# A decoder layer on 8 cores: rv projections ahead of the partition sum, gate rows through DRAM, and new orders in the third and fourth step

**Trace summary.** How to read it: one execution, slowest core, us unless ns; L and a number is a source line. 1 busy time by engine, 2 the same in 40 slices (tenths; PEclk the granted TensorE clock), 3 DMA queues, 4 the chain that set the end, 5 groups by cost and what they waited for, 6 DMA issues and landing times.

```text
span 614.8 us, 12964 instructions; the slowest of 8 cores (611.1 to 614.8 us)
## 1 busy us (share of the span) xinstructions
PE 567.9 (92%) x3284; PEld 283.0 (46%) x3284; DVE 433.4 (71%) x1251; ACT 366.6 (60%) x828; POOL 304.0 (49%) x472
## 2 busy tenths in 40 slices
PE   0466998999999999999999999999999999999995
PEld 0323644544444444444444444444444444444442
DVE  2499545867789666966696776866686669777656
ACT  1621167674677676676667666767666666765343
POOL 2130672545455555655555455555565555544441
PEclk9977799999999999999999999999999999999999
DMA  7999999745556565466666656656555673443204
GB/s 147 280 227 197 161 191 217 216 119 150 129 144 154 97 138 153 132 154 154 156 139 140 159 131 144 123 141 144 141 138 151 154 155 105 120 120 103 70 18 172
DMA packets 105000, 90.47 MB, mean 147 GB/s; under 512 B 87648, under 2 KB 88032, under 8 KB 104672
## 3 DMA queue, kind: packets, MB, share of 16 engines
q1 hardware_dynamic: 101520, 77.05, 49.3%
q0 software_dynamic: 3408, 12.58, 12.9%
HBM read 64.19 MB, written 16.78 MB: 132 GB/s over the span
## 4 chain that ended last, share of the span: by engine, by line
PE 79%; DMA 6%; DVE 4%; issue 4%; ACT 3%; POOL 2%; SPq 1%; DVEq 0%; POOLq 0%; ACTq 0%
PE pr L435 24%; PE pq L435 16%; PE p L435 16%; PE pq L502 15%; DMA stage<-w_ada 3%; DMA xf<-x 2%; PE pr L460 1%; PE p L534 1%; PE p L480 1%; PE p L482 1%; PE p L489 1%; PE p L467 1%; DMA qkT<-qk 1%; SPq L206 1%; DVE w_out_sb L1120 1%
## 5 line engine op out<-in xcount | busy, mean ns | idle before, releaser
L435 PE MATMUL pr<-w_in_sb,hT 128*128 128x512 bf16 x736 | 170.9, 382 | 0.4 <-ACT vh L791 0.4
L435 PE MATMUL p<-w_in_sb,hT 128*128 128x512 bf16 x504 | 118.9, 379 | 0.0
L435 PE MATMUL pq<-w_in_sb,hT 128*128 128x512 bf16 x504 | 114.9, 380 | 0.0
L435 PEld LDWEIGHTS pr<-w_in_sb,hT 128*128 128x128 bf16 x736 | 71.9, 98 | 87.7 <-issue 7.5
L1066 DVE TENSOR_TENSOR tmpz<-pq,gp 128x512 f32<-128x512 f32 x58 | 39.8, 689 | 93.1 <-ACT junk L825 93.0
L502 PE MATMUL pq<-w_out_sb,yT 128*128 128x512 bf16 x464 | 105.0, 379 | 0.0
L770 ACT ACTIVATE hT<-hT,shT,gsT 128x128 bf16<-128x128 bf16 x200 | 79.6, 493 | 0.0
L791 ACT ACTIVATE vh<-pr,lnb,lnr 128x128 f32<-128x128 f32 x120 | 45.1, 457 | 50.6 <-POOL lnb L317 50.6
L435 PEld LDWEIGHTS pq<-w_in_sb,hT 128*128 128x128 bf16 x504 | 48.3, 98 | 52.8 <-issue 1.3
L825 ACT ACTIVATE junk<-pq 128x512 bf16<-128x512 f32 x58 | 34.7, 598 | 62.9 <-PE pq L502 62.7
L502 PEld LDWEIGHTS pq<-w_out_sb,yT 128*128 128x128 bf16 x464 | 45.3, 98 | 54.9 <-issue 1.1
(11 more groups left out here) (170 smaller groups left out, 857.3 us busy)
## 6 DMA issues: line engine op xcount, KB each, us to landing
xf<-x SPq DMA_DIRECT2D x32, 512.0 KB, 5.2
xb<-x SPq DMA_DIRECT2D x29, 512.0 KB, 3.5
out<-xb SPq DMA_DIRECT2D x29, 512.0 KB, 5.4
w_in_sb<-w_in POOLq DMA_DIRECT2D x10, 512.0 KB, 25.0
stage<-w_ada POOLq DMA_DIRECT2D x8, 512.0 KB, 14.3
stage<-w_gate POOLq DMA_DIRECT2D x2, 1024.0 KB, 26.0
xb<-w_qk SPq DMA_DIRECT2D x3, 512.0 KB, 20.9
gp<-w_qk SPq DMA_DIRECT2D x2, 512.0 KB, 31.0
```

Source lines behind the costliest of these rows:

```text
L435: ins = e.matmul(ps, lhsT=hT[c % 3][:, k, :], rhs=w_in[:, group, k, :], start=(k == 0), stop=(k == 7))
```

**Old kernel.**

- time, median of 3 runs: 617.1 us (616.38 to 619.09)
- profiled execution: 616.41 us; span of its slowest core 614.8 us
- busy: TensorE, VectorE, ScalarE, GpSimd: 567.9, 433.4, 366.6, 304.0 us
- chain that ended last: PE 79%, DMA 6%, DVE 4%, issue 4%, ACT 3%
- 40 to 60 us: PE busy 12.22, DVE 18.39; mean granted clock of TensorE 0.67; DMA share 1.03
- 60 to 75 us: PE busy 15.00, DVE 8.41; mean granted clock 0.67; DMA share 1.04
- 75 to 90 us: PE busy 13.94, DVE 8.72; mean granted clock 1.00; DMA share 1.04
- 120 to 140 us: PE busy 18.93 of 20.00, DVE 14.10; clock 1.00; DMA share 0.44
- 140 to 160 us: PE busy 19.76 of 20.00, DVE 14.92; clock 1.00; DMA share 0.54

**Computes.**

```python
h = rmsnorm(x, g_pre) * (1 + scale) + shift           # shift, scale, gate = split(silu(c) @ w_ada + b_ada)
gu, gv, gg, rq, rk, rv, rg = split(h @ w_in)          # 7 x 512 columns
# gMLP, per chunk of 128 positions and group of 128 columns
y_gmlp = gu * (tril(w_s) @ group_layernorm(gv) + b_s) * silu(gg)
# retention, 4 heads of 128, chunks of 128, state S carried from chunk to chunk
q, k = rotary(rq), rotary(rk) * 128 ** -0.5
o = (q @ k.T * decay_mask) @ rv + (q * q_decay) @ S   # then S = S * chunk_decay + (k * k_decay).T @ rv
y_ret = group_layernorm(o) * silu(rg)
out = x + gate * rmsnorm(concat(y_gmlp, y_ret) @ w_out, g_post)
```

**Patch.** The rv projections of chunks 0 to 2 are put ahead of the partition sum, in other PSUM banks; the sum, the first row's scores and the second transposition follow them. The gate's columns are laid out so that SyncE can store them as two rows in DRAM and load each back to all partitions (`gp`), at the start of its step s=4; the diagonals and their products go. In the steps s=3 and s=4 several operations of ScalarE, VectorE and GpSimd change places, and the first transposition of x in the loop (chunk 3) comes earlier on TensorE.

```diff
     cpk_d = dt_in("cpk", [128, C_N])
+    grow_d = nc.dram_tensor("gate_rows", [NB, D], F32, kind="Internal").ap()
...
-        b_v = lambda c: (p2, pq0, p5)[c] if c < N0 else p5
+        b_v = lambda c: (p4, p2, pq0)[c] if c < N0 else p5
...
@@ -255,6 +255,12 @@
             for s in range(N0, G - 1):
                 if XT <= s + 2 < G:
                     x_transpose(s + 2)
+                if s == 4:
+                    e.wait_ge(s_["dve_gT"], 2)
+                    e.dma_start(out=grow_d.rearrange("b (p k) -> p b k", k=8), in_=gT[:]).then_inc(d_["gs"], 16)
+                    e.wait_ge(d_["gs"], 16)
+                    for b in range(NB):
+                        load(gp[b][:], grow_d[b:b + 1, :].to_broadcast([128, D]), "gp")
                 if s + 5 < G:
                     front(s + 5)
...
             rs(4)
-            rs(5)
             for s in range(N0, G - 1):
                 g, c = s - 1, s - LO
                 lnr_(s)
+                if s == N0:
+                    rs(5)
                 ln(s)
-                if s + 3 < G:
-                    rs(s + 3)
-                rot(s)
-                gnr_(g)
+                if s == N0:
+                    gnr_(g)
+                    rot(s)
+                    rs(6)
+                else:
+                    if s + 3 < G:
+                        rs(s + 3)
+                    rot(s)
+                    gnr_(g)
                 if 0 <= c:
                     zr_(c)
                 yr(g)
...
 
-            first_q0k0()
+            e.wait_ge(d_["w_rv"], 32)
+            e.wait_ge(s_["dve_gs"], 16)
+            project(b_v(0), 0, O_RV, "pe_v")
             e.wait_ge(s_["dve_rot"], 1)
-            e.wait_ge(d_["w_rv"], 32)
-            project(b_v(0), 0, O_RV, "pe_v")
+            project(b_v(1), 1, O_RV, "pe_v")
+            qk_transpose(0)
             e.wait_ge(s_["dve_rot"], 2)
-            project(b_v(1), 1, O_RV, "pe_v")
-            e.wait_ge(s_["dve_s4"], 1)
-            e.matmul(p7[:, 16:24], lhsT=ones_f[:], rhs=qk0[:], start=True, stop=True).then_inc(s_["pe_s4"], 1)
-            qk_transpose(0)
-            e.wait_ge(s_["dve_rot"], 3)
             project(b_v(2), 2, O_RV, "pe_v")
             scores(0)
             kv(0)
-            e.wait_ge(s_["dve_vp"], 1)
+            first_q0k0()
+            e.wait_ge(s_["dve_msk"], 1)
+            qk_transpose(1)
+            e.wait_ge(s_["dve_vp"], 2)
             e.wait_ge(d_["w_gv"], 32)
             project(b_gv(0), 0, O_GV, "pe_gv")
+            e.wait_ge(s_["dve_s4"], 1)
+            e.matmul(p7[:, 16:24], lhsT=ones_f[:], rhs=qk0[:], start=True, stop=True).then_inc(s_["pe_s4"], 1)
+            scores(1)
             o_(0)
-            qk_transpose(1)
-            e.wait_ge(s_["dve_vp"], 2)
+            e.wait_ge(s_["dve_rot"], 3)
             project(b_gv(1), 1, O_GV, "pe_gv")
-            scores(1)
             e.wait_ge(s_["dve_T"], 1)
             kv(1)
             e.wait_ge(s_["dve_vp"], 3)
...
             project(b_gg(1), 1, O_GG, "pe_gg")
+            e.wait_ge(s_["dve_T"], 2)
+            x_transpose(3)
...
             project(b_u(1), 1, O_GU, "pe_u")
-            e.wait_ge(s_["dve_T"], 2)
-            x_transpose(3)
...
             qk_transpose(2)
-
-            def gate_rows(half, n):
-
-                e.wait_ge(s_["dve_diag"], n)
-                if half == 1:
-                    e.wait_ge(s_["dve_gp"], n - 1)
-                e.matmul(p6, lhsT=ones_f[:], rhs=diag[half], start=True, stop=True).then_inc(s_["pe_gb"], 1)
...
-                if s in (4, 8):
-                    e.wait_ge(s_["dve_yg"], s)
-                    gate_rows(0, s // 2 - 1)
...
                 project(b_rg(s), s, O_RG, "pe_rg")
-                if s in (4, 8):
-                    gate_rows(1, s // 2)
...
                     out(c)
-                if s in (4, 8):
-                    e.wait_ge(s_["dve_gp"], s // 2)
...
 
             def qkT_(g):
                 e.wait_ge(s_["pe_qkT"], min(g, NQ) + 1)
-                if g >= 1:
+                if g == 1:
+                    e.wait_ge(s_["pe_sc"], 1)
+                elif g > 1:
                     e.wait_ge(s_["pe_o"], g)
...
 
             sq(0)
+            xs(0)
             sq(1)
-            xs(0)
             sq(2)
             xs(1)
             xs(2)
...
             hT_half(3)
             yT_(0)
-            sq(4)
             yT_(1)
             qkT_(2)
+            sq(4)
             xs(4)
             sq(5)
             for s in range(N0, G - 1):
                 g, c = s - 1, s - LO
+                if s == N0:
+                    vh_(s)
                 if s + 2 < G:
                     xs(s + 2)
                 if s + 3 < G:
                     sq(s + 3)
                 if XT <= s + 1 < G:
                     hT_half(s + 1)
-                vh_(s)
+                if s > N0:
+                    vh_(s)
...
-                if n == 0:
-                    e.wait_ge(s_["dve_msk"], g + 1)
-                    e.wait_ge(s_["dve_s4"], 2)
-                    e.tensor_copy(out=msT[0:1, ::128], in_=s4[0:1, :, g // NCH]).then_inc(s_["dve_ms"], 1)
+                if n == 0 and g > 0:
+                    first_scores(g)
+
+            def first_scores(g):
+                e.wait_ge(s_["dve_msk"], g + 1)
+                e.wait_ge(s_["dve_s4"], 2)
+                e.tensor_copy(out=msT[0:1, ::128], in_=s4[0:1, :, g // NCH]).then_inc(s_["dve_ms"], 1)
...
             rot_sin(1)
-            e.wait_ge(s_["pe_q0"], 1)
-            e.tensor_copy(out=U[:], in_=p7[:, 0:8]).then_inc(s_["dve_q0"], 1)
-            e.wait_ge(s_["dve_q0"], 1)
-            e.tensor_tensor(out=qk0[:], in0=p7[:, 8:16], in1=U[:], op=ALU.mult).then_inc(s_["dve_s4"], 1)
             rot_cos(2)
             rot_sin(2)
-            e.wait_ge(s_["pe_s4"], 1)
-            e.tensor_tensor(out=s4[:], in0=p7[:, 16:24].rearrange("p (h b) -> p h b", b=NB),
-                            in1=cpk[:, C_GI:C_GI + 4].unsqueeze(2).to_broadcast([128, 4, NB]), op=ALU.mult).then_inc(s_["dve_s4"], 1)
             vp_(0)
             vp_(1)
             vp_(2)
             e.wait_ge(s_["dve_ws"], 1)
             mask(0)
             state(0)
+            e.wait_ge(s_["pe_q0"], 1)
+            e.tensor_copy(out=U[:], in_=p7[:, 0:8]).then_inc(s_["dve_q0"], 1)
+            e.wait_ge(s_["dve_q0"], 1)
+            e.tensor_tensor(out=qk0[:], in0=p7[:, 8:16], in1=U[:], op=ALU.mult).then_inc(s_["dve_s4"], 1)
+            e.wait_ge(s_["pe_s4"], 1)
+            e.tensor_tensor(out=s4[:], in0=p7[:, 16:24].rearrange("p (h b) -> p h b", b=NB),
+                            in1=cpk[:, C_GI:C_GI + 4].unsqueeze(2).to_broadcast([128, 4, NB]), op=ALU.mult).then_inc(s_["dve_s4"], 1)
+            first_scores(0)
...
             ug_yg(2)
-            rt(4)
-            rt(5)
-
-            def diagonals(b):
-                if b > 0:
-                    e.wait_ge(s_["pe_gb"], 2 * b)
-                for half in range(2):
-                    e.tensor_tensor(out=h4(diag[half]), in0=identf[:].unsqueeze(1).to_broadcast([128, 4, 128]),
-                                    in1=gT[:, half * 4:(half + 1) * 4, b].unsqueeze(2).to_broadcast([128, 4, 128]),
-                                    op=ALU.mult).then_inc(s_["dve_diag"], 1)
-
-            def gate_copy(b, half):
-                e.wait_ge(s_["pe_gb"], 2 * b + half + 1)
-                e.tensor_copy(out=gp[b][:, half * 512:(half + 1) * 512], in_=p6).then_inc(s_["dve_gp"], 1)
...
                     ug_yg(s - 1)
                 if s == 4:
...
-                    pg = pq[:, 0:16].rearrange("p (k b) -> p k b", b=NB)
...
+                    pg = pq[:, 0:16].rearrange("p (k b) -> p b k", b=NB)
+                    e.tensor_tensor(out=gT[:], in0=pg, in1=baT[:, 16:24].unsqueeze(1).to_broadcast([128, NB, 8]), op=ALU.add).then_inc(s_["dve_gT"], 1)
...
+                    e.tensor_tensor(out=gT[:], in0=gT[:], in1=gpostT.unsqueeze(1).to_broadcast([128, NB, 8]), op=ALU.mult).then_inc(s_["dve_gT"], 1)
                 mask(g)
-                if s == 4:
-                    diagonals(0)
+                if s == N0:
...
-                if s + 3 < G:
+                if s == N0:
+                    rt(5)
+                elif s + 3 < G:
...
-                if s == 6:
-                    diagonals(1)
-                if s in (4, 8):
-                    gate_copy(s // 4 - 1, 0)
-                    gate_copy(s // 4 - 1, 1)
+                if s == N0:
+                    rt(6)
                 if s % 4 == 3 and s // 4 + 1 < G // 4:
                     table(s // 4 + 1)
...
                     if c == 0:
-                        e.wait_ge(s_["dve_gp"], 2)
+                        e.wait_ge(d_["gp"], 16 * NB)
...
         w_ada=f(wa.transpose(3, 1, 0, 2, 4)).reshape(D, 2 * D),
-        w_gate=f(w_ada[:, 2 * D:].reshape(8, 128, D).transpose(1, 0, 2)).reshape(128, 8 * D),
...
```

(25 more changed lines are left out.)

**Estimate beforehand.** From about 58 us on TensorE was taken to set the time. 617.1 us less 9.6 plus a new stall of 5 gave 612.5; predicted 612.0 us, range 606.0 to 617.0.

**Effect.** The edit cost 1.5% of the run time.

The kernel became slower: 626.57 us median (625.72 to 627.35) against 617.22 (616.38 to 619.09), a ratio of 1.0149 with a 95% interval of 1.0131 to 1.0166. The profiled execution took 626.13 us. All times are of executions in the faster of the chip's two states; one execution of the third experiment, 700.03 us with the cores of one die at a mean granted clock of 0.85 to 0.86, is left out.

A forecast was written before the change was run, and what follows sets the result against it.

The forecast's parts named there:

- a gain of 9.6: On TensorE: 3 us at the front, 3.1 us from reordered waits, 3.5 us from four dropped products with ones.
- a new stall of 5: At scores of chunk 4: TensorE waits about 5 us for the transposition by DMA, behind the gate rows' transfers.
- The store's wait: In SyncE's order ahead of the fourth qkT transposition: waiting for the gate rows' store, some 2.5 us.
- The loads: In SyncE's queue ahead of the fourth qkT transposition: two gate row loads of 512 KB, 3.5 us.
- the unlikely case: At the transposition: held 12 us or more, idle TensorE loses its clock, about 620 us; chance of slower 0.11.
- The front: Start of TensorE's work: sum behind three rv projections, first o perhaps 2.5 us sooner, second o's chain sooner; 3 us gained.
- the cap that the forecast named: At the front: rv weights, queued behind the last w_ada slice, may land only near 58 us, limiting the gain.
- The estimate of 3.5 us: Partition sum behind rv: runs at the higher clock, 3.5 us instead of 7.
- The reordered waits: TensorE waits removed by reordering: 0.6 us for hT, 0.9 third mask, 1.6 two qkT copies; 3.1 us.
- The four products with ones: Gate products on TensorE that go, about 0.9 us each; 3.5 us gained.

The follow-up runs named there:

- the third experiment: Changed kernel with the partition sum alone put back ahead of the rv projections of the first chunks; 623.51 us median, ratio 1.0109.

**Why the prediction was wrong.**

The forecast was 612.0 us; its sum, 617.1 less a gain of 9.6 plus a new stall of 5, gives 612.5, and the half microsecond between them has no term. Measured were 626.57 us. In the means of the eight cores the kernel lost 4.2 us up to the second o, gained 1.6 and 1.1 up to the first output product, lost 10.1 up to the scores of chunk 5 and gained 1.7 behind them, 9.9 us lost in all.

**The main cause is the place of the gate rows' store and loads in SyncE's order.** The forecast named this path and sized it at 5 us. It is 7.9 us more between the first output product and the scores of chunk 4, and 2.2 us more of slow clock behind them: some 10 us. SyncE issues the store of the gate rows, waits for it, issues two loads of 512 KB, and only then the transposition by DMA that the scores of chunk 4 need. That transposition landed 15.7 us behind the load of x that SyncE issues just ahead of the store, in the mean of the cores; before, it landed 8.5 us behind the same load. With store, wait and loads moved ahead, into a stretch in which SyncE was idle, and nothing else changed, it landed 9.2 us behind that load and the kernel took 620.18 us, 6.4 us less. The terms of the forecast's 5 us, one by one:

- The store's wait was set at 2.5 us and was 4.67 on the slowest core (4.0 to 6.1 on the eight), for 8 KB. It stood behind a load of 512 KB issued 0.4 us earlier, and on every core it landed about 0.2 us behind that load. With nothing in front, the same store let SyncE go on after 1.64 us (124.51 to 126.15). The Trainium skill ("DMA: Bandwidth & Descriptors", section "Queues, rings and completion order") says that a transfer's semaphore is written only after the earlier writes of the same DMA engine; these numbers agree with that. With the store alone moved ahead the transposition landed 3.0 us sooner and the kernel took 624.12 us, 2.2 us less.
- The loads were set at 3.5 us, and that was right: with them moved ahead as well, the transposition landed another 3.5 us sooner.
- The forecast let about 1 us of the two hide, since w_out would be ready sooner. Nothing was hidden: the scores of chunk 4 came 7.9 us later behind the first output product, more than the 6.5 us of store and loads. The 1.4 us above that stayed when both were moved ahead. Half of them is that TensorE starts the output product 0.2 us behind the load of x instead of 0.9, so that it arrives sooner, as forecast; the other half is a landing still 0.7 us later, and its cause is open.
- The low clock after the stall was put only into the unlikely case. It came on every core: from the scores of chunk 4 to those of chunk 5 the changed kernel took 19.3 us, the kernel before 17.1. On the slowest core the first eight products behind the wait took 3.28 us instead of 1.89, at a granted clock of 0.50.

**The front was forecast to gain 3 us and lost 4.2, the largest miss of any term.** The step that failed is that the sum counted as a plain cost in its old place, which rv would save by coming forward, and as 3.5 us at the higher clock in its new one. Before, it ran while VectorE and GpSimd made the first rotations and while the rv weights landed. In the place it left, TensorE waited 1.8 to 3.5 us for the rv weights, the cap that the forecast named, and 0.2 to 2.5 us for the copy of the transposed q and k: 3.9 us in the mean, of the 5.6 that the sum had taken there. Behind the state product of chunk 0 it overlapped almost nothing, as forecast (from 70 to 75 us VectorE was busy 0.12 us on the slowest core), and the first o waits for it. Nor did it get faster: its records took 4.6 to 6.9 us on the eight cores against 3.9 to 7.0 before. The clock fell to 0.50 within it on every core, on the slowest behind 2.2 us of waiting, but also on one that had waited only 0.2 us just before; what made it fall is not shown. The estimate of 3.5 us had been taken from the low clock of one core, the slowest (0.50 within the sum), as if the place had caused it; before, too, three cores ran the sum in 3.9 to 4.3 us. With the sum alone put back, the first o came 3.5 us sooner and the kernel took 623.51 us, 2.5 us less. The forecast also took the first o to be newly behind gv of chunk 0, where it had stood before; what is new ahead of it are the second transposition of q and k and the scores of chunk 1.

**The reordered waits were forecast at 3.1 us and gave 1.6** between the second and the fourth o. The copies of qkT (1.6 us) and the third mask (0.9) are no longer waited for there, as forecast. But the wait for hT did not go, it grew from 0.6 to 1.0 us, and the fourth mask is a new wait of 0.6 us.

**The four products with ones were forecast at 3.5 us, and that held about**: 1.1 us were gained between the fourth o and the first output product, with 0.5 us of a new wait for the last w_out slice in it, and 1.7 between the scores of chunk 5 and the end, where the second pair had stood.

With the gate rows' transfers moved ahead and the sum put back the kernel took 615.12 us, 0.29% (0.16 to 0.42) less than before. Something of the front is left even then: the first o comes 1.8 us later than before, with a new wait of 1.2 us for the first mask ahead of it. In the time of the slowest core the two edits together gain 2.1 us more than each alone added up; in the mean of the eight cores they nearly add (8.1 and 3.5 us, 11.9 together), so that surplus lies in how the cores differ, and why is not fully shown. What the traces show is that with both the wait at the scores of chunk 4 is 0.4 to 2.4 us and no core loses to the clock behind it, while with only the rows moved four cores still lose about 1.5 us there.

**What to carry to other kernels.**

Before an operation is taken off the busiest engine and given to a DMA queue, read the queue's own order: what it waits for at that place, what it feeds next, and whether the same transfers fit into a stretch in which the queue idles. A wait for a store can cost the time of what stands in front of it, as the 8 KB here cost the time of a 512 KB load. And before work is moved ahead of something slow, look at what ran under the slow part: if it covered another chain or a late weight, moving it only uncovers that; and look at more than the slowest core before a slow stretch is put down to its place.

**What was not expected of the hardware.**

The completion of one and the same 8 KB store took 1.64 us with an idle queue and 4.67 us right behind a load of 512 KB. With the rows moved ahead and the sum put back it took 1.6 us on six cores, but 2.5 and 3.4 us on the other two. With the gate rows alone moved ahead, the four cores that waited 2.3 to 3.0 us at the scores of chunk 4 lost about 1.5 us to the lower clock behind them, and the four that waited 0.6 to 1.4 us lost nothing; with the sum put back as well, one core waited 2.4 us and lost nothing. And the 32 small f32 records took 3.70 us on one core and 6.96 us on another of the same execution, at granted clocks of 1.00 and 0.50.
